# The columns of w_in in another order: za to k, latents in mid-stream, linear attention between gate slots

### What is the reference?

```python
D_MODEL, SEQ = 2048, 256           # x: (1, 256, 2048) f32, one layer
SPLIT_SIZES = (512, 512, 64, 1024,     # c_q, c_kv, k_rope, z_a
               1024, 1024,             # u_b, z_b
               512, 512, 1024,         # q_c, k_c, v_c
               16, 1024, 3 * 2048)     # gate_lr, z_c, gates: 13392 columns
h = rmsnorm(x, norm_g)
proj = h @ w_in
(c_q, c_kv, k_rope, z_a, u_b, z_b, q_c, k_c, v_c, gate_lr, z_c, gates) = jnp.split(proj, ...)
y_a = mla_branch(c_q, c_kv, k_rope, mla_q_norm, mla_kv_norm, mla_w_uq, mla_w_ukv, cos, sin) * jax.nn.silu(z_a)
y_b = pool_branch(u_b, pool_w, pool_scale) * jax.nn.silu(z_b)
y_c = gla_branch(q_c, k_c, v_c, gate_lr, gla_w_gate, gla_b_gate, gla_norm) * jax.nn.silu(z_c)
p = jnp.einsum('bsnw,nwd->bsnd', jnp.stack([y_a, y_b, y_c], axis=2), w_branch)
g = jax.nn.sigmoid(gates.reshape(B, S, 3, D) + b_merge)
out = rmsnorm(x + jnp.sum(g * p, axis=2) @ w_out, final_norm)
```

### What was edited?

One group of `w_in` columns, za, ub, zb, q, k (4,096 columns, 16,384-byte runs), becomes the stage `w`. The latents (1,024 columns) become four slots of four tiles each, between w7 and w8. The rotary key and the rank (80 columns) come from `small_w`, a copy that the host lays out, loaded once behind x. The gate slots lose the rank's 16 columns and come after all w slots. The latent attention's steps stand between w8 and w15, the linear attention's between gate slots; `pool` and `uv` follow the last gate slot, and `vc` stands ahead of the branches. The spread of the bias rows moves ahead of the transposition of x, its copies from ScalarE to VectorE; the keys are copied from PSUM before they are decayed.

```diff
-A_COLS = C_QC
-G_COLS = G_RANK + WIDTH + 3 * D
+W_COLS = C_VC - C_ZA
+G_COLS = WIDTH + 3 * D
-SLOTS = {"a": (KT, 1, A_COLS), "g": (KT, 1, G_COLS), "qk": (8, 2, 2 * LORA), "vc": (8, 2, WIDTH), "uq": (4, 1, HEADS * QW),
+SLOTS = {"lat": (4, 4, 2 * LORA), "w": (KT, 1, W_COLS), "g": (KT, 1, G_COLS), "vc": (8, 2, WIDTH), "uq": (4, 1, HEADS * QW),
...
-STREAM = (_all("a") + _some("g", 0, 3) + _all("pool") + _all("uq") + _some("g", 3, 5) + _all("uk") + _some("g", 5, 10) + _all("uv")
-          + _some("g", 10, KT) + [s for name in ("qk", "branch1", "vc", "branch0", "branch2", "out", "last") for s in _all(name)])
+STREAM = (_some("w", 0, 8) + _all("lat") + _some("w", 8, 11) + _all("uq") + _some("w", 11, 13) + _all("uk") + _some("w", 13, KT)
+          + [s for name in ("g", "pool", "uv", "vc", "branch1", "branch0", "branch2", "out", "last") for s in _all(name)])
...
+            sp.dma_start(small, small_w).then_inc(small_landed, 16)
...
+            def linear_qk(kt, w):
+
+                first, end = kt == 0, kt == KT - 1
+                for h in range(G_HEADS):
+                    mm(bank[QC_BANK][group(h), 0:G_DK], h_own[:, kt, :], w[:, W_Q + h * G_DK:W_Q + (h + 1) * G_DK], start=first, stop=end)
+                for h in range(G_HEADS):
+                    last = mm(bank[K_BANKS[h // 2]][:, h % 2 * SEQ:(h % 2 + 1) * SEQ], w[:, W_K + h * G_DK:W_K + (h + 1) * G_DK], hT[:, kt, :],
+                              start=False, stop=end and h % 2 == 1)
                 last.then_inc(slot_used, 1)
...
+            wide(0, 8)
+            pe.wait_ge(small_landed, 16)
+            for kt in range(KT):
+                first, end = kt == 0, kt == KT - 1
+                if kt % 4 == 0:
+                    w_lat = slot("lat", kt // 4)
+                w = w_lat[:, kt % 4]
+                for tb in range(TB):
+                    tokens = hT[:, kt, tb * P:(tb + 1) * P]
+                    mm(bank[tb], tokens, w[:, LORA:2 * LORA], start=first, stop=end)
+                    mm(bank[LAT_BANK][:, KR_AT[tb]:KR_AT[tb] + SMALL], tokens, small[:, kt, :], start=False, stop=False)
+                for j in range(G4):
+                    last = mm(bank[LAT_BANK][group(j), 0:P], h_own[:, kt, :], w[:, j * P:(j + 1) * P], start=False, stop=end)
+                if kt % 4 == 3:
+                    last.then_inc(slot_used, 1)
...
-            gates_and_zc(0, 1)
+            wide(8, 9)
             pe.wait_ge(const_landed, 16)
             pe.wait_ge(c_done, 2)
...
-            gates_and_zc(1, 2)
+            wide(9, 10)
...
+            gates_and_zc(8, 9)
+            pe.wait_ge(coef_done, 1)
+            for q in range(4):
+                if q:
+                    pe.wait_ge(glaT_done, q)
+                for n in range(4):
...
+                last.then_inc(gla_mixed, 1)
+                gates_and_zc(9 + q, 10 + q)
+            gates_and_zc(13, KT)
...
+            vc_slots(0, 4)
+            turn(bank[LINEAR_BANK], yb, yb_done, 1, yb_turned)
+            turn(bank[1], ya, ya_done, 2, ya_turned)
+            vc_slots(4, 8)
```

More of the change, by code:

```diff
@@ L205, in trunk_kernel @@
         k_decay = soft.rearrange("p (h t) -> p h t", h=G_HEADS)
-        c_tok = sb("c_tok", [P, TB, LORA])
-        cT_mem = sb("cT_mem", [P, LT * SEQ])
+        lat_mem = sb("lat_mem", [P, TB * LORA + LT * SEQ])
+        small = lat_mem[:, 0:KT * SMALL].rearrange("p (k n) -> p k n", k=KT)
+        c_tok = lat_mem[:, 0:TB * LORA].rearrange("p (b c) -> p b c", b=TB)
+        cT_mem = lat_mem[:, TB * LORA:]
         ckvT = cT_mem.rearrange("p (k t) -> p k t", k=LT)
@@ L294, in trunk_kernel @@
         f_rstd, y_done, f_ms, y_high_done = (sem("f_rstd"), sem("y_done"), sem("f_ms"), sem("y_high_done"))
+        small_landed, lr_done, zero_set, k_copied = (sem("small_landed"), sem("lr_done"), sem("zero_set"), sem("k_copied"))
+        lr_turned = sem("lr_turned")
         def group(j):
@@ L299, in trunk_kernel @@
         MERGE_ORDER = (1, 0, 2)
[L300 to L305, removed]
+        LAT_BANK, KR_AT = 2, (P, P + SMALL)
+        K_BANKS, QC_BANK = (3, 6), 7
+        ZC_BANK, GATE_BANKS = 4, (5, 6, 7)
+        LINEAR_BANK = 3
+        VC_BANK, YC_BANK, OUT_BANK = 0, 4, 5
+        BRANCH_BANK = (1, 2, 3)
         block = ctx.enter_context(nc.Block())
@@ L355, in own @@
                 return h_own[:, kt, :]
+            pe.wait_ge(rows_landed, 32)
+            for n in range(R_END // NCOL):
+                mm(bank[3 + n], spread_in, row_in[:, n * NCOL:(n + 1) * NCOL], start=True, stop=True).then_inc(rows_spread, 1)
             pe.wait_ge(x_landed[0], 16)
@@ L371, in _ @@
             pe.wait_ge(band_done, 1)
+            pe.wait_ge(rows_copied, R_END // NCOL)
             for q in range(4):
@@ L376, in _, with gates_and_pool @@
                 last.then_inc(pool_mixed, 1)
[L378 to L382, removed]
             pe.wait_ge(own_copied, 1)
-            pe.wait_ge(rows_landed, 32)
             pe.wait_ge(poolT_done, 4)
-            for kt in range(KT):
-                first, end = kt == 0, kt == KT - 1
[L390 to L397, removed]
+            pe.wait_ge(ones_set, 1)
+            pe.wait_ge(zero_set, 1)
+            for b in (*K_BANKS, LAT_BANK):
+                mm(bank[b], ones[0:1, 0:P], zero_row, start=True, stop=False)
+            def gates_and_pool(kt, w):
+                first, end = kt == 0, kt == KT - 1
+                w_z = w[:, 0:W_Q].rearrange("p (s n) -> p s n", s=3)
                 for j in range(G4):
@@ L401, in _, with wide @@
                 for j in range(G4):
-                    last = mm(bank[5][group(j), 0:256], poolT[:, kt, group(j)], w_z[:, 1, j * 256:(j + 1) * 256], start=first, stop=end)
-                last.then_inc(slot_used, 1)
-                if kt < R_END // NCOL:
-                    spread_rows(kt)
+                    mm(bank[5][group(j), 0:256], poolT[:, kt, group(j)], w_z[:, 1, j * 256:(j + 1) * 256], start=first, stop=end)
+            def linear_qk(kt, w):
[5 more added lines that the diff above has]
+                              start=False, stop=end and h % 2 == 1)
+                last.then_inc(slot_used, 1)
+            def wide(first_kt, end_kt):
+                for kt in range(first_kt, end_kt):
+                    w = slot("w", kt)[:, 0]
+                    gates_and_pool(kt, w)
+                    linear_qk(kt, w)
+            wide(0, 8)
[13 more added lines that the diff above has]
+                    last.then_inc(slot_used, 1)
             def turn(dst, src, ready, at, done):
@@ L419, in gates_and_zc @@
                     w = slot("g", kt)[:, 0]
-                    mm(bank[LR_BANK][0:G_RANK, 0:SEQ], w[:, 0:G_RANK], hT[:, kt, :], start=first, stop=end)
                     for j in range(G4):
-                        mm(bank[ZC_BANK][group(j), 0:256], h_own[:, kt, :], w[:, G_ZC + j * 256:G_ZC + (j + 1) * 256], start=first, stop=end)
+                        mm(bank[ZC_BANK][group(j), 0:256], h_own[:, kt, :], w[:, j * 256:(j + 1) * 256], start=first, stop=end)
                     for n in range(3):
@@ L455, in _ @@
             pe.wait_ge(cq_done, 1)
+            pe.wait_ge(lr_done, TB)
             nc.tensor.transpose(bank[1][:, 0:P], cq_tok, ident).then_inc(cq_turned, 1)
[L457 to L467, removed]
+            for tb in range(TB):
+                last = nc.tensor.transpose(bank[2][0:G_RANK, tb * P:(tb + 1) * P], lr_tok[:, tb, :], ident)
+            last.then_inc(lr_turned, 1)
+            wide(10, 11)
             pe.wait_ge(cqT_done, 1)
@@ L470, in _ @@
             project("uq", bank[0], 2 * QW, lambda kt, j: cqT[:, kt, :])
-            gates_and_zc(3, 4)
+            wide(11, 12)
+            pe.wait_ge(lrT_done, 1)
             pe.wait_ge(q_rope_done, 2)
@@ L478, in _ @@
             last.then_inc(q_turned, 1)
-            turn(bank[2], yb, yb_done, 1, yb_turned)
-            gates_and_zc(4, 5)
+            wide(12, 13)
             pe.wait_ge(qT_done, 2)
@@ L495, in _ @@
                 last.then_inc(q_lat_turned, 1)
-            gates_and_zc(6, 7)
+            wide(14, KT)
             pe.wait_ge(q_latT_low, 1)
@@ L511, in _ @@
             last.then_inc(scores_ready, 1)
-            gates_and_zc(7, 8)
+            pe.wait_ge(za_done, 1)
+            pe.wait_ge(zb_silu, 1)
+            pe.wait_ge(pooled_done, 1)
+            pe.wait_ge(k_copied, 2)
+            pe.wait_ge(qc_done, 1)
+            gates_and_zc(0, 1)
+            for n in range(2):
+                last = nc.tensor.transpose(bank[LINEAR_BANK][:, n * P:(n + 1) * P], pooled[:, n * P:(n + 1) * P], ident)
+            last.then_inc(pooled_turned, 1)
             pe.wait_ge(probs_done, 2)
@@ L530, in _, with logits @@
                 last.then_inc(lat_mixed, 1)
-            gates_and_zc(9, 10)
+            gates_and_zc(2, 4)
+            pe.wait_ge(pooledT_done, 1)
+            pe.wait_ge(gate_w_landed, 16)
+            def logits(h):
```

(144 more changed lines are left out.)

28 lines of the change are left out of this document (8 added, 20 removed).

### What did one profiled run look like?

How to read it: one execution, slowest core, us unless ns; L and a number is a source line. 1 busy time by engine, 2 the same in 40 slices (tenths; PEclk the granted TensorE clock), 3 DMA queues, 4 the chain that set the end, 5 groups by cost and what they waited for, 6 DMA issues and landing times.

```text
span 492.2 us, 4896 instructions; the slowest of 8 cores (488.2 to 492.2 us)
## 1 busy us (share of the span) xinstructions
PE 319.2 (65%) x2250; PEld 144.1 (29%) x2250; DVE 37.5 (8%) x84; ACT 38.2 (8%) x71; POOL 31.0 (6%) x79
## 2 busy tenths in 40 slices
PE   0699987674766362695715555799995456545555
PEld 0664433332321121231312111387672111101001
DVE  0240000001100000000100000240121001010000
ACT  2310300002000000100000000260000000000000
POOL 0288100000100000000000000000000000000000
PEclk9999998987767586797867877699999565767556
DMA  8999999999999999999999999999999999999991
GB/s 256 341 343 335 346 345 346 343 353 344 353 303 354 334 353 338 343 349 345 346 338 348 339 346 335 329 337 348 338 330 321 346 345 346 349 342 340 344 321 37
DMA packets 15367, 162.99 MB, mean 331 GB/s; under 512 B 1625, under 2 KB 3038, under 8 KB 8174
## 3 DMA queue, kind: packets, MB, share of 16 engines
q1 hardware_dynamic: 14720, 162.27, 96.5%
q10 hardware_dynamic: 626, 0.40, 0.3%
HBM read 162.41 MB, written 0.26 MB: 331 GB/s over the span
## 4 chain that ended last, share of the span: by engine, by line
DMA 50%; PE 27%; issue 20%; DVE 1%; SPq 1%; ACT 1%; POOL 0%; POOLq 0%; DVEq 0%; ACTq 0%
DMA ring<-w_in_dram 39%; PE bank L566 6%; DMA ring<-mla_w_uv_dram 5%; PE bank L426 5%; DMA ring<-mla_w_uq_dram 4%; PE bank L394 3%; DMA x_tok<-x_dram 2%; PE bank L366 2%; PE bank L346 2%; PE bank L399 1%; PE bank L562 1%; PE bank L420 1%; PE bank L382 1%; PE bank L506 1%; SPq L322 1%
## 5 line engine op out<-in xcount | busy, mean ns | idle before, releaser
L426 PE MATMUL bank<-ring,h_own 128*32 128x512 f32 x384 | 74.3, 848 | 0.0
L420 PE MATMUL bank<-h_all,ring 128*16 128x256 f32 x32 | 15.2, 575 | 80.0 <-DMA ring<-w_in_dram 80.0
L394 PE MATMUL bank<-ring,h_all 128*128 128x512 f32 x64 | 38.4, 685 | 14.7 <-DMA ring<-w_in_dram 13.5
L625 PE MATMUL bank<-ring,h_all 128*32 128x512 f32 x112 | 22.8, 964 | 16.8 <-DMA ring<-w_out_dram 16.3
L426 PEld LDWEIGHTS bank<-ring,h_own 128*32 128x32 f32 x384 | 21.8, 154 | 37.6 <-issue 37.3
L566 PE MATMUL bank<-h_all,ring 128*128 128x256 f32 x128 | 30.9, 396 | 0.0
L420 PEld LDWEIGHTS bank<-h_all,ring 128*16 128x16 f32 x32 | 2.0, 104 | 88.6 <-DMA ring<-w_in_dram 83.6
L422 PE MATMUL bank<-ring,h_own 128*32 128x256 f32 x128 | 27.8, 592 | 0.0
L566 PEld LDWEIGHTS bank<-h_all,ring 128*128 128x128 f32 x128 | 24.5, 197 | 5.0 <-issue 1.8
L366 PE MATMUL bank<-rstd_diag,x_tok 128*128 128x128 f32 x64 | 10.0, 335 | 16.4 <-DVE rstd_diag L747 16.4
L346 PE MATMUL bank<-ring,yaT 128*32 128x512 f32 x64 | 13.8, 1008 | 10.2 <-DMA ring<-w_branch_dram 10.2
(11 more groups left out here) (188 smaller groups left out, 245.6 us busy)
## 6 DMA issues: line engine op xcount, KB each, us to landing
ring<-w_in_dram SPq DMA_DIRECT2D x16, 3592.0 KB, 24.4
ring<-w_in_dram SPq DMA_DIRECT2D x16, 2080.0 KB, 23.1
ring<-w_branch_dram SPq DMA_DIRECT2D x12, 2048.0 KB, 26.7
ring<-w_in_dram SPq DMA_DIRECT2D x16, 1024.0 KB, 20.3
ring<-w_out_dram SPq DMA_DIRECT2D x7, 2048.0 KB, 28.1
ring<-mla_w_uq_dram SPq DMA_DIRECT2D x4, 768.0 KB, 16.3
x_tok<-x_dram SPq DMA_DIRECT2D x2, 1024.0 KB, 9.2
ring<-mla_w_ukT_dram SPq DMA_DIRECT2D x1, 2048.0 KB, 24.8
```

What stands on the lines that cost most here:

```text
L394: mm(bank[tb], tokens, w[:, LORA:2 * LORA], start=first, stop=end)
L420: mm(bank[LR_BANK][0:G_RANK, 0:SEQ], w[:, 0:G_RANK], hT[:, kt, :], start=first, stop=end)
L426: last = mm(bank[GATE_BANKS[n]][group(j), :], h_own[:, kt, :], w[:, at:at + NCOL], start=first, stop=end)
L625: last = mm(bank[OUT_BANK][group(j), :], mT[:, kt % 4, group(kt // 4)], w[:, t, j * NCOL:(j + 1) * NCOL], start=False, stop=False)
```

### What were the times without the change?

| what | before |
|---|---|
| time, median of 3 runs | 495.06 us (494.63 to 495.41) |
| profiled execution: its own time, span of its slowest core | 493.97 us, 492.2 us |
| spans of the 8 cores | 488.2 to 492.2 us |
| DMA | 162.99 MB, mean 331 GB/s |
| queue q1 (the stream) | 14720 packets, 162.27 MB, 96.5% |
| TensorE matmuls, weight loads | 319.2 us (65%), 144.1 us (29%) |
| VectorE, ScalarE, GpSimd | 37.5, 38.2, 31.0 us |
| chain that ended last | DMA 50%, PE 27%, issue 20% |

### What was predicted before the run?

The prediction took the kernel to be bound by its weight stream, one queue moving 162 MB. Its sum was 495.1 + 5.5 - 2 = 498.5 us, with a range of 492.5 to 504.5 us.

### Did it help?

New time over old: 1.0207, so slower.

| | before | after |
|---|---|---|
| time, median of 4 runs each | 495.24 us (494.63 to 495.80) | 505.62 us (505.27 to 506.13) |
| ratio, 95% interval | | 1.0207 (1.0179 to 1.0235) |
| profiled execution: its own time, span of its slowest core | 493.97 us, 492.2 us | 506.13 us, 504.3 us |
| spans of the 8 cores | 488.2 to 492.2 us | 495.9 to 504.3 us |
| queue q1 | 162.27 MB, 96.5% | 162.27 MB, 94.2% |

The bytes of the stream are the same to the last digit; the queue's share of the span fell. The profile after says where: the last three lines of its second part (40 slices of 12.6 us) have two holes, at slice 4 and at slices 10 and 11.

A forecast was written before the change was run, and what follows sets the result against it.

The forecast's parts named there:

- The stream's bytes: Whole weight stream: the change moves the same bytes, 162 MB on one queue, so streaming time hardly changes.
- The block of latents: Between w7 and w8: a latent slot takes 10.7 us of TensorE against 6.1 us of transfer; sixteen tiles some 45 us.
- 2 to 4 us behind the last latent slot: Fourth uq slot: the queue runs ahead 43.5 us from the first latent landing, then dries for 2 to 4 us.
- 2 to 3 us for the next w slots: Next two w slots need w8 and w9 used, with TensorE waiting for the latents' norm between: 2 to 3 us more.
- A tile of latents: TensorE's work on one latent tile of 128 rows, now standing alone: 2.68 us.
- The linear attention between the gate slots: Gate slots, of 10.7 us each: the linear attention's steps fit into them.
- TensorE mostly waits for landings: Kernel before: the queue's engines are full, 344 GB/s between 31 and 56 us, and TensorE mostly waits for landings.
- a thin stretch at 284 to 317 us: Stream at 284 to 317 us, with a share of 0.97 before: about 1 us to win.
- the runs: Stage w: 16,384-byte runs replace 16,640-byte ones, which already ran at 344 GB/s; 1 us allowed as gain.
- The 4 KB runs of the latents: Latent slots: the 4 KB runs of q and k turn into 4 KB runs of the latents; streaming time hardly changes.

### Why the prediction fell short

The prediction was slower by 3.4 us, to 498.5 (its own terms add up to 498.6); the change cost 10.4, to 505.6.

**What held.** The stream's bytes stayed the same and the kernel is bound by the stream. The block of latents stalls the stream, as TensorE takes longer for a latent slot than its transfer does: foreseen were 2 to 4 us behind the last latent slot and 2 to 3 us for the next w slots; measured were 4.8 us of missing bytes at 110 to 145 us, in the mean of the cores. A tile of latents took 2.67 us of TensorE (2.68 foreseen), the block 45.3 us (45 foreseen). The linear attention between the gate slots shows no cost: from 145 to 480 us the changed kernel moved 341.5 GB/s against 340.8.

**The step that failed: TensorE was taken to start as before, with time to spare.** The prediction had no term for the bias rows that the change spreads ahead of the transposition of x. They wait for their transfers until 14 us, then take 8.9 us of TensorE, and the transposition starts at 24.4 instead of 16.4 us; the matmuls that set three banks to zero take 4.0 more. TensorE took its first slot at 43.1 us instead of 31.0. The ring holds five slots and was full at about 44 us; the stream moved 16 GB/s between 44 and 48 us. With the spread alone put back between the w slots the kernel took 500.4 us instead of 505.6; with the spread alone moved to the front, the kernel before lost 0.63%, some 3 us. The prediction took it that TensorE mostly waits for landings. The row that it read beside this, for 31 to 56 us, has TensorE busy 24.96 of 25 us, working off slots that had landed before it began, so that time put ahead of it was not free.

**The main cause** of the whole loss is TensorE's work ahead of the end of the latents, start included: it keeps the ring's places for longer than the stream takes to fill the others. With the spread back between the slots and two fifths of TensorE's work on 14 of the 16 latent tiles left out, the stream's order and runs as changed, the kernel took 495.9 us, 1.0015 (0.9998 to 1.0031) of the kernel before, against 1.0207 for the whole change. The two parts are not two independent costs: with the latents spread between the w slots, moving the spread back as well, behind the first two of them, brought nothing (1.0129 of the kernel before against 1.0101, with intervals that overlap), since the stall went to the first latent slot, at 56 to 64 us.

**Sizes that were off.** The prediction took off 2 us: 1 for a thin stretch at 284 to 317 us, and 1 for the runs, though its 16,384-byte runs replace 16,640-byte ones that already ran at 344 GB/s. Behind 145 us the changed kernel gained 0.7 us in all. The 4 KB runs of the latents were counted as neutral, as they replace those of q and k; where they land, at 56 to 80 us, the stream moved 312 GB/s against 344. 2.3 us are missing there, of which about half came back when the spread was put back (329 GB/s); the other half, some 1 us, stayed when a part of the latents' work was left out too, and fits the runs, which no run here isolated. TensorE's clock, which the prediction did not count on either, goes with the size of the first hole: on the core whose granted clock stayed at 1.00 behind the start there was no first hole, on the slowest it was 0.56 and 0.59 for 8 us.

### What carries over to other kernels?

When one engine frees the ring that a bound stream fills, write two columns, slot by slot: when the stream can have landed it, and when the engine can have used it, from the engine's real start. Time put ahead of the first slot isn't made good by the engine's idle time later, since that idle time is a wait for the stream that has been stopped; TensorE's average share of 65% in the kernel before says nothing of it. Regrouping columns for the stream's sake regroups the engine's work too: 2.7 us per tile that were hidden in slots of 6.2 us stand alone in slots of 1.5 us per tile.

### What was not expected of the hardware?

A matmul of the spread (4 rows, 512 columns) took 1052 ns in front of the kernel, where TensorE had been idle since the start, and ten of them stayed that slow for 8.9 us; between slots of the kernel before the median was 640 ns. The granted clock of 12 to 31 us reads 1.00, that is 2.4 GHz, in both kernels, so here the durations and the granted clock disagree. Section "Part 1: The HAM clock gate" of "TensorE: Matmul & The Clock Gate" in the Trainium skill says that an idle array runs at 1.2 GHz; the durations go with that, the granted clock of the trace does not show it. Why all ten stayed slow, with TensorE busy, is open. During the matmuls with one row that set the banks to zero, and behind them, the granted clock of core 6 was 0.56 at 40 to 44 us and 0.59 at 44 to 48 us, so mostly the lower level of 1.2 GHz, though TensorE was busy 4.00 of 4 us in both. On core 7 the same matmuls, behind a like pause of TensorE (0.97 us against 0.91), left it at 1.00; what decides between the two isn't shown.

The bias rows (40 KB) and a tile of 2 KB, issued at 1.64 and 2.26 us on ScalarE's queue, were both there only at 14.06 us, 11.8 us after the second, while x and the first slots came through SyncE's. Two transfers ahead of them on ScalarE's queue, of 176 and 14 KB, landed 8.4 and 12.2 us after their issue. Section "Queues, rings and completion order" of "DMA: Bandwidth & Descriptors" in the Trainium skill says that both queues have rings on the same 16 engines, which take turns by packets; the 11.8 us agree with shared engines, but how much of them is the other queue's packets, and how much the transfers ahead on the same queue, no run here separates.
